# Two transformer layers on one core: one table of constants, rows spread by products with ones, an eighth weight buffer, and an up product of 512 columns

## The chip, the core and the metric

The kernel runs on one core of one Trainium2 chip. Its time is the device time of one execution in microseconds (us); lower is better. The kernel before took 753.24 us, the median of three runs (752.58 to 753.93).

## The reference

256 tokens with 1024 features go through two different layers, everything in float32. Cut to what matters:

```python
# first layer
mod = silu(c) @ w_ada + b_ada                      # 1024 -> 6 x 1024
sh_m, sc_m, gt_m, sh_f, sc_f, gt_f = split(mod, 6)
h = rmsnorm(x, norm_mix_g) * (1 + sc_m) + sh_m
q, k, v, f_logit, u = split(h @ w_in)              # 8 heads of 64; u has 512 columns
log_f = log_sigmoid(f_logit + b_fgate)             # forget gate of each head
attn = softmax(q @ k / 8 + F[t] - F[s], causal) @ v    # F = cumsum(log_f)
pool = (trailing_mean(u, 2 | 4 | 8 | 16) - u) @ w_pool * pool_scale
x = x + gt_m * (concat(attn, pool) @ w_out)
h = rmsnorm(x, norm_ffn_g) * (1 + sc_f) + sh_f
# router: the best of 4 groups, then the best 2 of its 8 experts
x = x + gt_f * moe(h)                              # 32 SwiGLU experts, 1024 -> 256 -> 1024
x = rmsnorm(x, norm_final_g)
# second layer
u = rmsnorm(x, norm1_g) @ w_in_2                   # 5632 columns
o_sb = stick_breaking_attention(...)               # 8 heads
o_hg = hgrn2(...)                                  # gated recurrence, 4 heads, chunks of 64
x = x + (g_a * (o_sb @ w_o_sb) + g_b * (o_hg @ w_o_hg)) @ w_out_2
a = square(relu(rmsnorm(x, norm2_g) @ w_ff1))      # up, 1024 -> 4096
x = x + a @ w_ff2                                  # down, 4096 -> 1024
out = rmsnorm(x, final_g)
```

## The kernel before

**Stages.** The order of the work of each engine is written out by hand, in one function for each engine and stage: the mixer (attention and pooling of the first layer), the MoE, the hybrid layer and the feed-forward. `sp_mixer`, `pe_mixer`, `act_mixer`, `dve_mixer` are the mixer's on SyncE, TensorE, ScalarE and VectorE, and so on. Engines wait for each other by counters: `e.wait_ge(*at(name))` waits until the step called `name` is done, `loaded(n)` until the small load `n` has landed, `landed(i)` until weight piece `i` has.

**Weights.** All large weights go through one list of 1 MB pieces of 128 x 2048 floats, which SyncE loads in the order of the list over one DMA queue. `sp_load(e, upto)` (L440) issues the pieces up to a number, `sp_piece` (L462) one of them, after waiting until the piece that had the same buffer before is used up (`freed`); `sp_small` (L465) issues a small load. SyncE works in order: a piece that waits holds up all loads behind it. Each piece has a buffer of the `ring` by the table `slot`: seven ordinary buffers `raw0` to `raw6` in turn, and at some times other memory. E0 is the first piece of the experts, which is loaded into X, the buffer of the input x, and so waits until TensorE has turned x (`("x0", "turned", 3)`). `first` is the list of buffers of the first experts' pieces, `turns` that of those after, `ends` that of the last. The pieces from E1 on are those of the hybrid layer, and 162 is the first of the feed-forward. The pieces of the modulation are ahead of E0: `quarter` pieces (`in_w_ada_q`) first, then `ai[(b, k)]`, half k of block b of `w_ada`, 512 of the 6144 columns each.

**Products in three parts.** The activations and the weights of the mixer, the hybrid layer and the feed-forward are split into a high and a low part that TensorE multiplies at its fast rate. ScalarE makes the high part of a weight piece (`whi`, L486), VectorE the low one (`wlo`, L503); XH and XL are those of the activations, `n1` to `n4` the normalised inputs. Each product is then three, and all products are issued by one line (L423):

```python
def mm3(e, o, l, r, start, stop):
    mm(e, o, l[0], r[0], start, False)
    mm(e, o, l[0], r[1], False, False)
    return mm(e, o, l[1], r[0], False, stop)
```

`feature_major` runs it over weights (stationary, 128 x 128) and all 256 tokens: output 128 columns x 256 tokens, two of them in one PSUM bank. The experts use the unsplit weights.

**The mixer.** The two halves of x are turned early, q, k and v follow as their pieces land. `dve_quarter` makes the first two modulation vectors from quarter pieces and writes the modulated input XT. The band matrices (`bands`, 4 x 128 x 384) are the trailing means as a product. `pe_ada(b)` sums a modulation block over the partitions by a product with a matrix of ones (1/32 from block 6 on). Blocks 10 and 11 are gt_f; they are summed in the midst of the x1 products, and VectorE adds them to GTF, the bias b_ada loaded as 128 equal rows. `pT` takes the turned attention weights (L991), `late` is the causal mask.

**MoE.** `pe_moe` first keeps TensorE busy with products of no use (`pe_awake`), waits for the router's choice (`mask`), and then runs the experts in quarters y: gather, gate and up, down, combine. norm_final_g is loaded as 128 equal rows into GTM (`fin`).

**Feed-forward.** `pe_ff` goes through 8 blocks of 512 hidden columns. Block j is the up product (`feature_major`, two banks of 4 to 7) and then the down product of block j - 1 (`pe_ff2`, 96 products of 512 columns). ScalarE takes relu of the two halves (L2387), VectorE multiplies it by the PSUM bank (L2428), which makes the square, ScalarE and VectorE split that into FH and FL. In VectorE's queue the squaring stands between the low parts of the weight pieces.

The functions that the diff touches, with what calls them:

Of the kernel before, what the change touches and what calls it, by code (L numbers as in the profile page):

```python
# [9 lines left out]
NR = 7  # L10
NS = 4

CONSTS = [("ident", 128), ("o32", 128), ("eps", 1), ("su", 128), ("ones", 128), ("neg", 256), ("maskA", 8), ("sel8", 8),
          ("iota1", 64), ("desc", 8), ("ui", 128), ("negst", 128), ("hgm", 320), ("reset", 256)]
NCONST = sum(n for _, n in CONSTS)
NFIRST = 257
NSOON = NFIRST + 528


def const_table():  # L20
# [5 lines left out]
    t["ui"] = -1.0 * (p >= f)  # L26
    t["o32"] = np.full((128, 128), 1.0 / 32)
    t["ones"] = np.ones((128, 128))
    t["neg"] = np.concatenate([np.zeros((128, 128)), np.where(f <= p, 0.0, -1e30)], 1)
    t["negst"] = np.where(p < f, 0.0, -1e30)  # L30
# [4 lines left out]
    t["eps"] = np.full((128, 1), 1e-6)  # L35
    def pairs(l, f):
# [4 lines left out]
    t["hgm"] = np.concatenate([pairs(5, f) | pairs(6, f), p == own] + [pairs(l, own) for l in range(5)], 1)  # L41
    t["reset"] = np.broadcast_to((np.arange(256) % 64 != 0), (128, 256))
    return np.ascontiguousarray(np.concatenate([np.asarray(t[n], np.float32) for n, _ in CONSTS], 1))


def band_table():
# [3 lines left out]
    for w in (2, 4, 8, 16):  # L50
        cnt = np.minimum(t + 1, w)
        b = np.where((s <= t) & (s > t - w), 1.0 / cnt, 0.0) - (s == t)
        out.append(np.concatenate([b[0:128], b[128:256, 128:256]], 1))
# [54 lines left out]
def build(nc, a, out):  # L108
# [3 lines left out]
    with root:  # L112
# [17 lines left out]
        cst = sb("cst", [128, NCONST])  # L130
        C, o_ = {}, 0
        for name, n in CONSTS:
            C[name] = cst[:, o_:o_ + n]
            o_ += n
        sb("gap2", [128, 32])
# [4 lines left out]
        XH = tensors(both)("XH", [128, 8, 256], fr)  # L140
        XL = tensors(both)("XL", [128, 8, 256], fr)
# [3 lines left out]
        cc = sb("cc", [128, 8])  # L145
        ce = sb("ce", [128, 8])
        cact = sb("cact", [128, 8])
        gcol = sb("gcol", [128, 4, 8])
        badc = sb("badc", [128, 48])
# [10 lines left out]
        lbr = sb("lbr", [128, 2, 4])  # L160
        lb = sb("lb", [128, 4])
        nbg = sb("nbg", [128, 16])
        hng = sb("hng", [128, 4])


        sb("gap1", [128, 120])
# [3 lines left out]
        bfg = t1("bfg", [128, 8])  # L170
        wf = t1("wf", [128, 8, 32])
        psc = t1("psc", [128, 4])
        crep = t1("crep", [128, 8, 32])
        t1("gap3", [128, 48])
# [15 lines left out]
        pT = [t1(f"pT{i}", [128, 384]) for i in range(2)] + [xn[:, 0, 384 * i:384 * i + 384] for i in range(2)]  # L190
# [10 lines left out]
        acc = [t1(f"acc{i}", [128, 512]) for i in range(2)]  # L201
        p1.close()
        WR, WS = [GTM[:, 288 * i:288 * i + 288].rearrange("p (a b) -> p a b", a=8) for i in range(2)]
        RB, RS = GTM[:, 576:612], GTM[:, 612:648]
# [38 lines left out]
        p2.close()  # L243

# [4 lines left out]
        ta = tensors(p3a)  # L249
        xn2 = ta("xn2", [128, 2, 1024])  # L250
        hgk = ta("hgk", [128, 4, 256])
# [21 lines left out]
        RQ = ta("rqrow", [128, 256])[:, :]  # L273
        p3a.close()
# [63 lines left out]
        ring = [r[:, :] for r in raw] + [GT[:, :]] + [x[:, :] for x in early] + [flat(X[:, :, :]), flat(G[1][:, :, :]), flat(ym[:, :, :])]  # L338
        HL, EARLY = NR + 2 * NS, len(raw)
        XP, GP, YP = EARLY + 4, EARLY + 5, EARLY + 6  # L340
        fixed = {qi[(k, f)]: EARLY + 2 * (f - 1) + k for f in (1, 2) for k in range(2)}
        slot, use, earlier, in_slot, last_exp = [], [], [], {}, {}
        taken = 0
        for i in range(NP):
            if i == E0:
                last = [(taken + k) % NR for k in range(NR)]
# [10 lines left out]
            else:  # L357
                k = (taken if i < E0 else i) % NR
# [8 lines left out]
        small = {n: sem(f"ld_{n}") for n in ("c", "first", "cst", "later", "badc", "g", "x", "wf", "bfg", "bands", "pw", "psc", "gtf",  # L367
# [2243 lines left out]
```

## Time and profile before

| | |
|---|---|
| median of three runs | 753.24 us (752.58 to 753.93) |
| profiled execution: own time | 752.74 us |
| its span, from the first to the last instruction | 750.9 us |
| mean granted TensorE clock | 0.969 |
| busy: TensorE, VectorE, ScalarE, GpSimd | 91%, 49%, 39%, 6% of the span |
| read from HBM | 208.32 MB, mean 279 GB/s |

In the rows, PE is TensorE (PEld its loading of weights), DVE VectorE, ACT ScalarE, POOL GpSimd, SP SyncE with SPq its queue of issues; L423 is line 423 of the kernel. Times are in us from the start of the span. "a<-b,c" names the output and the inputs; buffer numbers are left out, so `raw` is any of the raw buffers. What stands in brackets is the idle time of the engine ahead of the instruction and what ended it.

### The profile page before, as it was taken

What the parts mean: (1) busy time and instruction counts of PE and PEld (TensorE: products, weight loads), DVE (VectorE), ACT (ScalarE), POOL (GpSimd) and SP (SyncE); (2) the same over time, 40 slices, a digit from 0 to 9 for tenths busy, and PEclk for the clock granted to TensorE, in tenths of its full rate; (3) what the DMA queues carried; (4) which work ended last, traced back from release to release, by engine and by line L of the source; (5) the groups of instructions that cost most, each with busy time, mean ns of one, the idle gap of its engine ahead of it and who ended that gap; (6) DMA issues with size and microseconds to landing.
All of it is one profiled execution on the core that took longest, in us unless ns stands there. A gap on an engine that the chain in (4) does not pass through costs nothing.

```text
span 750.9 us, 12901 instructions
## 1 busy us (share of the span) xinstructions
PE 685.9 (91%) x5426; PEld 527.3 (70%) x5426; DVE 365.0 (49%) x577; ACT 289.6 (39%) x423; POOL 48.8 (6%) x84
## 2 busy tenths in 40 slices
PE   3999999999968678677999999999999999999996
PEld 3987878853312122123999989998989899998895
DVE  3667871431110100104867987645875654555543
ACT  4245440241111010004676542668266544344532
POOL 0000000000000000000048750000000000000000
PEclk9999999999988697979999999999999999999999
DMA  8999999999999999999954534430554545664001
GB/s 354 405 414 417 356 425 424 428 425 426 427 427 427 425 427 426 425 425 423 356 194 149 204 124 171 158 112 7 219 206 160 216 150 196 224 224 168 1 0 57
DMA packets 31438, 210.27 MB, mean 280 GB/s; under 512 B 4624, under 2 KB 5008, under 8 KB 6544
## 3 DMA queue, kind: packets, MB, share of 16 engines
q1 hardware_dynamic: 31376, 209.38, 69.1%
q8 instruction: 46, 0.75, 0.4%
q14 instruction: 16, 0.13, 0.0%
HBM read 208.32 MB, written 1.05 MB: 279 GB/s over the span
## 4 chain that ended last, share of the span: by engine, by line
PE 71%; DMA 23%; DVE 2%; SPq 1%; issue 1%; ACT 1%; DVEq 0%
PE psum L423 69%; DMA raw<-in_w_exp 16%; DMA raw<-in_w_in_t 3%; DMA raw<-in_w_in 3%; SPq L465 1%; PE psum L431 1%; DMA raw<-in_w_ada_q 1%; ACT whi L486 0%; DVE X L2461 0%; ACT XT L2408 0%; DVE dT L1001 0%; ACT XH L849 0%; DVE wlo L503 0%; ACT G L1282 0%; DVE xn L991 0%
## 5 line engine op out<-in xcount | busy, mean ns | idle before, releaser
L423 PE MATMUL psum<-XH,whi 128*128 128x256 f32 x736 | 211.3, 287 | 5.3 <-DVE XL L656 2.3
L423 PE MATMUL psum<-XL,whi 128*128 128x256 f32 x736 | 208.2, 283 | 0.0
L423 PE MATMUL psum<-XH,wlo 128*128 128x256 f32 x736 | 208.2, 283 | 0.0
L503 DVE TENSOR_TENSOR wlo<-raw,whi 128x2048 fp32r<-128x2048 f32 (+1 forms) x88 | 168.7, 1957 | 37.4 <-ACT whi L486 37.4
L486 ACT ACTIVATE whi<-raw 128x2048 fp32r<-128x2048 f32 (+1 forms) x79 | 139.3, 1801 | 57.7 <-PE psum L423 37.8
L423 PEld LDWEIGHTS psum<-XH,whi 128*128 128x128 f32 x736 | 141.0, 192 | 10.4 <-issue 5.8
L423 PEld LDWEIGHTS psum<-XL,whi 128*128 128x128 f32 x736 | 141.1, 192 | 0.3
L423 PEld LDWEIGHTS psum<-XH,wlo 128*128 128x128 f32 x736 | 141.0, 192 | 0.0
L423 PE MATMUL psum<-raw,G 128*32 128x512 f32 x456 | 63.4, 675 | 19.4 <-DMA raw<-in_w_exp 11.2
L423 PEld LDWEIGHTS psum<-raw,G 128*32 128x32 f32 x456 | 13.9, 117 | 63.7 <-issue 31.7
L1266 ACT ACTIVATE WT<-psum 128x256 f32<-128x256 f32 x8 | 3.1, 384 | 126.4 <-PE psum L423 92.6
L423 PE MATMUL psum<-whi,FH 128*128 128x512 f32 (+1 forms) x132 | 50.6, 383 | 0.0
L423 PE MATMUL psum<-wlo,FH 128*128 128x512 f32 (+1 forms) x132 | 50.6, 383 | 0.0
L423 PE MATMUL psum<-whi,FL 128*128 128x512 f32 (+1 forms) x132 | 50.5, 383 | 0.0
L423 PE MATMUL psum<-raw,XT 128*32 128x512 f32 x248 | 33.6, 637 | 16.1 <-DMA raw<-in_w_exp 14.6
L1320 DVE TENSOR_TENSOR XT<-XT,psum 128x256 f32<-128x256 f32 x8 | 3.4, 421 | 72.0 <-ACT XT L1271 72.0
L1330 DVE TENSOR_TENSOR ym<-psum,GT 128x512 f32<-128x512 f32 x16 | 11.1, 692 | 52.9 <-PE psum L423 52.9
L1728 POOL TENSOR_TENSOR XT<-xn 128x128 f32<-128x128 f32 x12 | 9.2, 769 | 388.5 <-DVE xn L1991 385.0
L423 PE MATMUL psum<-ym,WT 128*128 128x512 f32 x64 | 32.5, 652 | 0.9 <-DVE ym L1330 0.9
L423 PEld LDWEIGHTS psum<-raw,XT 128*32 128x32 f32 x248 | 6.6, 110 | 37.0 <-DMA raw<-in_w_exp 17.8
L2428 DVE TENSOR_TENSOR af<-af,psum 128x512 f32<-128x512 f32 x16 | 11.0, 687 | 39.1 <-ACT af L2387 39.1
L2387 ACT ACTIVATE af<-psum 128x512 f32<-128x512 f32 x16 | 9.6, 598 | 50.4 <-PE psum L423 50.4
(350 smaller groups left out, 911.2 us busy)
## 6 DMA issues: line engine op xcount, KB each, us to landing
raw<-in_w_exp SPq DMA_DIRECT2D x88, 1024.0 KB, 25.8
raw<-in_w_ff SPq DMA_DIRECT2D x32, 1024.0 KB, 5.2
raw<-in_w_in SPq DMA_DIRECT2D x22, 1024.0 KB, 7.6
raw<-in_w_ada SPq DMA_DIRECT2D x16, 1024.0 KB, 11.3
raw<-in_w_in_t SPq DMA_DIRECT2D x8, 1024.0 KB, 18.1
X<-in_w_exp SPq DMA_DIRECT2D x6, 1024.0 KB, 26.4
raw<-in_w_ada_q SPq DMA_DIRECT2D x4, 1024.0 KB, 17.1
raw<-in_w_out_t SPq DMA_DIRECT2D x4, 1024.0 KB, 11.5
```

What stands on the lines that cost most here:

```text
L423: return e.matmul(o, l, r, start=start, stop=stop, skip_group_check=True)
L431: return e.transpose(o, x, C["ident"][0:p, 0:p])
L465: e.dma_start(dst, src).then_inc(small[name], 16)
L486: e.activation(whi[j % NS][:, x], ring[slot[i]][:, x], ACT.Copy).then_inc(*hi_made(("hi", j), ("hi", j, x.start // 1024)))
L503: e.tensor_tensor(wlo[j % NS][:, x], ring[slot[i]][:, x], whi[j % NS][:, x], ALU.subtract).then_inc(*steps_(("lo", j, x.start // 1024), *[ ...
L1266: e.activation(WT[y % 2][:, :], bank(("w", y))[:, 0:256], ACT.Copy).then_inc(*moe_act(("read", ("w", y)), ("WT", y)))
L1320: e.tensor_tensor(ac[b], sa[b], bank(("gu", y))[:, 256:512], ALU.mult).then_inc(*moe_dve(("read", ("gu", y)), ("act", y)))
L1330: e.tensor_tensor(ym[:, y % 2, cs], bank(("d", y, n))[:, :], GTF[:, cs], ALU.mult).then_inc(*moe_dve(("read", ("d", y, n)), ("y", y, n)))
L1728: e.tensor_tensor(ev[:, :, 1, :], bv[:, :, 1, :], ref, ALU.subtract).then_inc(*hyb_pool())
L2387: e.activation(af[q][:, :], bank((("ff1", j), q))[:, :], ACT.Relu).then_inc(*ff_act(("relu", j, q)))
L2428: e.tensor_tensor(af[q][:, :], af[q][:, :], bank((("ff1", j), q))[:, :], ALU.mult).then_inc(*ff_dve(("read", (("ff1", j), q)), ("square", ...
```

## The change

**Small loads.** All constants that are loaded but the bands, the pair masks and a few rows stand in one `table` of 573 columns (293 KB), that is loaded first, ahead of x. 20 small loads become 9. `ones`, the padded `wf`, the band matrices' zero parts, `RESET`, `UI` and `NEGST` are made on the chip by GpSimd (`pool_mixer` is new, `pool_hybrid` longer), `late` by VectorE out of `su`. The bands are loaded in 320 KB in place of 768 KB and unpacked by GpSimd; VectorE's first `pT` copy waits for that, because they land in the memory of `pT`. The pair masks of the hybrid layer are loaded at its start.

**Weight buffers.** There is one ordinary buffer more (`rawx`) for the mixer's pieces and the first experts' pieces, eight in turn (`cycle`); the pieces up to `ai[(8, 1)]`, one more than before, are issued ahead of the piece that waits for X.

**Rows.** b_ada of gt_f and norm_final_g are loaded as one row of 4 KB each, and spread over the partitions by a product with ones. For gt_f (`pe_gate_row`, `act_gate_row`) this moves from the mixer into the start of the MoE, in the place of awakening products; for norm_final_g it is done in quarters 4 and 5 of the experts. `act_ada` scales by 1/32, so one matrix of ones serves all.

**Up product.** XH and XL stand side by side in XB, and the high part of the weights is multiplied by both in one product of 512 columns; the low part by XH in one of 256. A block's output takes four banks. ScalarE copies the half that holds whi x XL, VectorE adds the other half, and takes max(0, s) x s.

```diff
+TABLE = [("ident", 128), ("eps", 1), ..., ("su", 128), ("c", 8), ("badc", 48), ("g", 32), ..., ("rb", 36), ("wf", 64)]
...
-        XH = tensors(both)("XH", [128, 8, 256], fr)
-        XL = tensors(both)("XL", [128, 8, 256], fr)
+        XB = tensors(both)("XB", [128, 2, 8, 256], fr)
+        XH, XL = XB[:, 0, :, :], XB[:, 1, :, :]
...
+        cycle = list(range(NR)) + [EARLY + 7]
...
-                last = [(taken + k) % NR for k in range(NR)]
+                last = [cycle[(taken + k) % len(cycle)] for k in range(len(cycle))]
...
-                k = (taken if i < E0 else i) % NR
+                k = cycle[taken % len(cycle)] if i < E0 else i % NR
...
+        def pe_gate_row(e, banks, b):
+            p = banks.take(e, ("ada", b))
+            e.wait_ge(*loaded("gtf"))
+            mm(e, p[:, :], ones[0:1, :], GTF[0:1, 512 * (b % 2):512 * (b % 2) + 512], True, False)
+            e.wait_ge(*at(("acc", b)))
+            mm(e, p[:, :], ones[:, :], acc[b % 2][:, :], False, True).then_inc(*moe_pe(("ada_sum", b), ("accread", b)))
+
+        def act_gate_row(e, b):
+            e.wait_ge(*at(("ada_sum", b)))
+            e.activation(GTF[:, 512 * (b % 2):512 * (b % 2) + 512], bank(("ada", b))[:, :], ACT.Copy).then_inc(
+                *moe_act(("read", ("ada", b)), ("mod", b)))
...
         def sp_mixer(e):
-            sp_small(e, "c", cc[:, :], a["c_t"])
+            sp_small(e, "table", cst[:, :], a["table"])
             sp_small(e, "x", X[:, :, :], a["x"][0].rearrange("(t p) d -> p t d", p=128))
-            sp_small(e, "first", cst[:, 0:NFIRST], a["consts"][:, 0:NFIRST])
-            sp_small(e, "badc", badc[:, :], a["b_ada_cols"])
-            sp_small(e, "g", gcol[:, :, :], a["g_cols"])
-            sp_load(e, 12)
-            sp_small(e, "wf", wf[:, :, :], a["w_f"])
-            sp_small(e, "bfg", bfg[:, :], a["b_fgate"][0:1, :].broadcast_to([128, 8]))
-            sp_small(e, "cst", cst[:, NFIRST:NSOON], a["consts"][:, NFIRST:NSOON])
             sp_load(e, 16)
             e.wait_ge(*at(("freed", qi[(0, 2)])))
-            sp_small(e, "bands", bands[:, :, :].rearrange("p a b -> p (a b)"), a["bands"])
+            sp_small(e, "bands", band_parts[:, 0:640], a["bands"])
             sp_small(e, "pw", pw[:, :, :], a["w_pool_t"])
-            sp_small(e, "psc", psc[:, :], a["pool_scale_cols"])
             sp_load(e, 24)
-            sp_small(e, "later", cst[:, NSOON:], a["consts"][:, NSOON:])
             e.wait_ge(*at(("freed", qi[(0, 1)])))
             sp_small(e, "wr", WR, a["w_router"])
-            sp_small(e, "rb", RB, a["b_router"][0:1, :].broadcast_to([128, 36]))
-            sp_small(e, "gtf", GTF, a["b_ada"][0:1, 5120:6144].broadcast_to([128, 1024]))
-            sp_load(e, ai[(8, 0)])
+            sp_small(e, "gtf", GTF[0:1, :], a["b_ada"][0:1, 5120:6144])
+            sp_load(e, ai[(8, 1)])
             sp_piece(e, E0)
...
+        def pool_mixer(e):
+            e.memset(ones[:, :], 1.0).then_inc(*mix_pool("ones"))
+            e.memset(acc[1][:, 0:256], 0.0).then_inc(*mix_pool())
...
+            e.tensor_copy(wf[:, :, 0:8], C["wf"].rearrange("p (a b) -> p a b", a=8)).then_inc(*mix_pool("wf"))
+            e.wait_ge(*at(("freed", qi[(0, 2)])))
+            e.memset(bands[:, :, 144:256], 0.0).then_inc(*mix_pool())
+            e.wait_ge(*loaded("bands"))
+            parts = band_parts[:, 0:640].rearrange("p (a b) -> p a b", a=4)
+            e.tensor_copy(bands[:, :, 256:384], parts[:, :, 0:128]).then_inc(*mix_pool())
+            e.tensor_copy(bands[:, :, 16:128], parts[:, :, 16:128]).then_inc(*mix_pool())
+            e.tensor_copy(bands[:, :, 0:16], parts[:, :, 128:144]).then_inc(*mix_pool())
+            e.tensor_copy(bands[:, :, 128:144], parts[:, :, 144:160]).then_inc(*mix_pool("bands"))
...
-            e.tensor_scalar(late[:, 0:128], C["neg"][:, 128:256], -1.0, None, ALU.mult).then_inc(*mix_dve())
-            e.tensor_scalar(late[:, 128:384], C["neg"], -1.0, None, ALU.mult).then_inc(*mix_dve("late"))
+            e.memset(late[:, 128:256].bitcast(fp), 0.0).then_inc(*mix_dve())
+            for o in (0, 256):
+                e.tensor_scalar(late[:, o:o + 128], C["su"], 1e30, None, ALU.mult).then_inc(*mix_dve("late"))
...
-                    for b in (10, 11):
-                        pe_ada(e, Banks([5 + 2 * (b % 2)]), b)
...
+            elif h == 0:
+                e.wait_ge(*at("bands"))
             e.tensor_copy(pT[h % 4][:, :], bank(("pt", h))[:, 0:384]).then_inc(*mix_dve(("read", ("pt", h)), ("pT", h)))
...
         def pool_hybrid(e):
             moe_ended(e)
+            e.memset(RESET[:, :], 1.0).then_inc(*hyb_pool())
...
+            e.tensor_scalar(UI[:, :], C["su"], 1.0, None, ALU.subtract).then_inc(*hyb_pool("ui"))
...
+            e.tensor_scalar(NEGST[:, :], UI[:, :], 1e30, None, ALU.mult).then_inc(*hyb_pool("negst"))
...
-                        e.activation(af[q][:, :], bank((("ff1", j), q))[:, :], ACT.Relu).then_inc(*ff_act(("relu", j, q)))
+                        e.activation(af[q][:, :].rearrange("p (a b) -> p a b", a=2), up_pair(q)[:, :, 256:512], ACT.Copy).then_inc(
+                            *ff_act(("small", j, q)))
...
-                        e.tensor_tensor(af[q][:, :], af[q][:, :], bank((("ff1", j), q))[:, :], ALU.mult).then_inc(
-                            *ff_dve(("read", (("ff1", j), q)), ("square", j, q)))
+                        e.tensor_tensor(s, s, p[:, :, 0:256], ALU.add).then_inc(
+                            *ff_dve(*[("read", (("ff1", j), n)) for n in (2 * q, 2 * q + 1)]))
+                        e.wait_ge(*ff_dve.last())
+                        e.scalar_tensor_tensor(out=af[q][:, :], in0=af[q][:, :], scalar=0.0, in1=af[q][:, :], op0=ALU.max,
+                                               op1=ALU.mult).then_inc(*ff_dve(("square", j, q)))
...
+        def pe_up(e, banks, j):
...
+                    mm(e, p[:, :], h[:, w], XB[:, :, c, :], c == 0, False)
+                    i = mm(e, p[:, 0:256], l[:, w], XH[:, c, :], False, c == 7)
...
-                    feature_major(e, banks, fj(1, j), "n4", ff_pe, ("ff1", j))
+                    pe_up(e, banks, j)
```

## Rows read from the trace of the kernel before

**Rows 1.** The page: its head and parts 1 and 2 (40 equal slices).

```profile
span 750.9 us, 12901 instructions
...
PE 685.9 (91%) x5426; PEld 527.3 (70%) x5426; DVE 365.0 (49%) x577; ACT 289.6 (39%) x423; POOL 48.8 (6%) x84
...
GB/s 354 405 414 417 356 425 424 428 425 426 427 427 427 425 427 426 425 425 423 356 194 149 204 124 171 158 112 7 219 206 160 216 150 196 224 224 168 1 0 57
```

**Rows 2.** The chain that ended last, in order: start, us, what.

```profile
3.40 6.38 DMA raw<-in_w_ada_q
...
11.90 0.33 SPq L462
...
20.43 22.75 DMA raw<-in_w_in_t
...
46.41 17.23 PE psum L423 x126
...
328.89 20.67 DMA raw<-in_w_in
...
566.13 172.81 PE psum L423 x1116
```

**Rows 3.** Timeline of SyncE's issues: start, us, queue, line.

```profile
1.18 0.42 SPq L465 DMA_DIRECT2D X<-in_x  x1
...
30.04 0.33 SPq L465 DMA_DIRECT2D bands<-in_bands  x1
...
79.63 0.33 SPq L462 DMA_DIRECT2D X<-in_w_exp  x1
```

**Rows 4.** DMA issues in the stretches of the issues named: size, us to landing.

```profile
X<-in_x SPq DMA_DIRECT2D x1, 1024.0 KB, 5.1
...
raw<-in_w_ada_q SPq DMA_DIRECT2D x1, 1024.0 KB, 25.8
...
bands<-in_bands SPq DMA_DIRECT2D x1, 768.0 KB, 22.3
...
X<-in_w_exp SPq DMA_DIRECT2D x1, 1024.0 KB, 5.6
...
GT<-in_norm_final_g SPq DMA_DIRECT2D x1, 512.0 KB, 11.0
```

**Rows 5.** Timeline of TensorE and VectorE in the mixer.

```profile
42.55 0.36 PE L423 MATMUL psum<-XH,whi 128*128 128x256 f32 x1 [0.64 <-DVE wlo L503]
...
46.41 0.38 PE L423 MATMUL psum<-XH,whi 128*128 128x256 f32 x1 [0.75 <-DVE XL L656]
...
40.77 0.23 DVE L883 TENSOR_SCALAR late<-cst 128x128 fp32r<-128x128 f32 x1 [5.21 <-DMA cst<-in_consts]
...
75.29 1.01 DVE L991 COPY pT<-psum 128x384 f32<-128x384 f32 x2
```

**Rows 6.** Timeline of TensorE in the feed-forward, down products and then up.

```profile
596.98 0.39 PE L423 MATMUL psum<-wlo,FH 128*128 128x512 f32 x1
...
598.57 0.39 PE L423 MATMUL psum<-whi,FL 128*128 128x512 f32 x1
598.79 0.28 PE L423 MATMUL psum<-XH,whi 128*128 128x256 f32 x1
...
601.19 0.28 PE L423 MATMUL psum<-XH,wlo 128*128 128x256 f32 x1
```

**Rows 7.** Timeline of VectorE in the feed-forward.

```profile
588.72 0.69 DVE L2428 TENSOR_TENSOR af<-af,psum 128x512 f32<-128x512 f32 x1 [1.85 <-ACT af L2387]
...
591.91 6.70 DVE L503 TENSOR_TENSOR wlo<-raw,whi 128x2048 fp32r<-128x2048 f32 x3 [1.12 <-ACT whi L486]
```

**Rows 8.** Timeline of GpSimd and VectorE in the hybrid layer.

```profile
385.78 0.40 POOL L1729 TENSOR_TENSOR XT<-xn 128x128 f32<-128x128 f32 x1
...
386.14 2.45 POOL L1728 TENSOR_TENSOR XT<-xn 128x128 f32<-128x128 f32 x1
...
385.86 4.87 DVE L503 TENSOR_TENSOR wlo<-raw,whi 128x2048 fp32r<-128x2048 f32 x2 [0.79 <-ACT whi L486]
```

More of the change, by code:

```diff
@@ L11 @@
 NS = 4
[L13 to L17, printed above, removed]
+TABLE = [("ident", 128), ("eps", 1), ("maskA", 8), ("sel8", 8), ("iota1", 64), ("desc", 8), ("su", 128), ("c", 8), ("badc", 48),
+         ("g", 32), ("psc", 4), ("bfg", 8), ("lb", 8), ("bg", 16), ("hng", 4), ("rb", 36), ("wf", 64)]
+NTABLE = sum(n for _, n in TABLE)
 def const_table():
@@ L129, in build @@
         raw += [sb(f"raw{NR + i}", [128, 2048]) for i in range(2 * NS)]
-        cst = sb("cst", [128, NCONST])
+        cst = sb("cst", [128, NTABLE])
         C, o_ = {}, 0
-        for name, n in CONSTS:
+        for name, n in TABLE:
             C[name] = cst[:, o_:o_ + n]
             o_ += n
-        sb("gap2", [128, 32])
+        ones = sb("ones", [128, 128])
         X = sb("X", [128, 2, 1024])
@@ L243, in build @@
         p2.close()
+        apart.close()
         p3 = ExitStack()
@@ L366, in build @@
         raw_landed = [sem(f"raw_landed{i}") for i in range(len(ring))]
-        small = {n: sem(f"ld_{n}") for n in ("c", "first", "cst", "later", "badc", "g", "x", "wf", "bfg", "bands", "pw", "psc", "gtf",
-                                             "fin", "wr", "rb", "lb", "bg", "hng", "fg")}
+        small = {n: sem(f"ld_{n}") for n in ("table", "x", "bands", "pw", "gtf", "fin", "wr", "pairs", "fg")}
         out_stored = [sem(f"out_stored{i}") for i in range(2)]
@@ L767, in act_mixer @@
                 if t == 0:
-                    e.wait_ge(*loaded("first"))
+                    e.wait_ge(*loaded("table"))
                 act_stat(e, t, loaded("x"), mix_act, "n1")
@@ L1008, in pe_mixer @@
             pe_quarter(e, ab, 0)
-            e.wait_ge(*loaded("first"))
+            e.wait_ge(*loaded("table"))
             pe_turn(e, vb, xn, 0, mix_pe, "n1")
@@ L1040, in pe_mixer @@
             p = ab.take(e, "cum")
+            e.wait_ge(*at("ones"))
             e.wait_ge(*at("lf"))
@@ L1340, in dve_route @@
             most, seen = [r8[i][:, 0, :] for i in range(2)], r8[2][:, 0, :]
-            e.wait_ge(*loaded("later"))
+            e.wait_ge(*loaded("table"))
             e.wait_ge(*at("n2rs"))
@@ L1529, in pe_down, with pe_awake @@
                 x.then_inc(*moe_pe(("freed", i), *[("down", y, n)] if f else []))
-        def pe_awake(e, n, before):
-            e.wait_ge(*at(("read", before)))
-            e.wait_ge(*loaded("later"))
+        def pe_awake(e, p, n):
             for i in range(n):
-                mm(e, ps[1][:, :], C["ident"], cst[:, NCONST - 512:], True, True)
+                mm(e, p[:, :], C["ident"], cst[:, 0:512], True, True)
         def pe_combine(e, y, n):
@@ L2032, in dve_hybrid @@
                 e.wait_ge(*at(("on_turned", hd)))
-                e.wait_ge(*loaded("hng"))
+                e.wait_ge(*loaded("table"))
                 e.wait_ge(*at(("g2", "out", 1)))
@@ L2467, in dve_bias, with up_pair @@
                 *ff_dve(("last", "part" if t else "bias", t)))
+        def up_pair(q):
+            return psum[:, 512 * (4 + 2 * q):512 * (6 + 2 * q)].rearrange("p (a b) -> p a b", a=2)
+        def pe_up(e, banks, j):
+            jj = fj(1, j)
+            for n in range(4):
+                p = banks.take(e, (("ff1", j), n))
+                for c in range(8):
+                    if n == 0:
+                        e.wait_ge(*at(("n4", "ready", c // 2)))
+                        if c % 4 == 0:
+                            e.wait_ge(*at(("lo", jj + c // 4)))
+                    h, l = whi[(jj + c // 4) % NS], wlo[(jj + c // 4) % NS]
+                    w = slice(512 * (c % 4) + 128 * n, 512 * (c % 4) + 128 * n + 128)
+                    mm(e, p[:, :], h[:, w], XB[:, :, c, :], c == 0, False)
+                    i = mm(e, p[:, 0:256], l[:, w], XH[:, c, :], False, c == 7)
+                i.then_inc(*ff_pe(*[(("ff1", j), "mm", n // 2)] if n % 2 else [], *[("wread", jj), ("wread", jj + 1)] if n == 3 else []))
         def pe_ff(e):
```

195 lines of the change are left out of this document (103 added, 92 removed).

## The prediction

> **What bounds the kernel now.** I read the page's head first [rows 1]: TensorE is busy for 91% of a span of 750.9 us, and the transfer rate stands at about 427 GB/s, one 1 MB weight piece each 2.45 us, through the first nineteen slices (357 us) but for a few; after that it falls to half and less. So there are two halves with different limits, and the chain of waits [rows 2] says where they meet. Its last DMA piece in the first half is in_w_in, issued at 328.89 us and landed 20.67 us later, at 349.56 us: the first weight piece of the hybrid layer, that stood in a full queue. From 566.13 us on, the chain is 172.81 us of matrix products in a row. The reader is to see this: the hybrid layer starts when the DMA queue has delivered everything ahead of its first piece, and from there TensorE decides. Time is won in the first half only if that piece lands earlier, and in the second only if the products take less.
>
> The queue is not full all along. The first five slices, up to 94 us, show 354 to 417 GB/s [rows 1]. What happens there is seen in the issue times and the landings together [rows 3, 4]: the expert piece that goes into X is issued at 79.63 us and lands after 5.6 us, where pieces in a full queue took 20 to 26 us. The queue had run empty, because the piece may be issued only after X has been turned by TensorE, and everything behind it in SyncE's queue waits too. So the stream after 85.2 us hangs on TensorE's progress at 79.6 us, not on the bytes sent before. That chain of products starts at 46.41 us [rows 2].
>
> **The start.** x lands at 1.18 + 5.1 = 6.28 us [rows 3, 4] and the first weight piece at 3.40 + 6.38 = 9.78 us [rows 2]: 3.50 us, of which 2.45 are the piece; the three small loads between them cost 1.05 us. The table (573 columns, 293 KB) goes ahead of x; at 427 GB/s it takes 0.7 us, while x has 2.6 us of latency in its 5.1. I take it as hidden there, 0.7 us at worst. So all pieces of the start come 1.05 us sooner.
>
> Behind the piece issued at 11.90 us, landed at 11.90 + 25.8 = 37.70 us [rows 2, 4], stand wf, bfg and cst, and then the piece that lands at 20.43 + 22.75 = 43.18 us [rows 2]: 5.48 us less 2.45 make 3.03 us for the three. They go: that piece lands 4.1 us sooner.
>
> TensorE cannot use all of it. Before 46.41 us its gaps are 0.64 us (for wlo, which VectorE made late because it had sat 5.21 us for cst) and 0.75 us (for XL, the end of that piece's split) [rows 5]. Both causes go. With the earlier start its chain comes 1.05 + 0.64 + 0.75 = 2.4 us sooner. Bounds: 0, if one wait that I do not see takes the place of these, and 4.1.
>
> **The buffer and the order of issue.** One buffer more lets each piece wait for the one eight before it, but the X piece waits for TensorE whatever the buffers: it lands at 85.2 - 2.4 = 82.8 us. What the eighth buffer and the moved limit (ai[(8, 1)]) bring is that one 1 MB piece more has been sent before that stop, in time in which the queue was empty: 2.45 us. Behind it the norm_final_g load shrinks from 512 KB [rows 4] to 4 KB: 1.2 us at 427 GB/s. bands, cst and gtf shrink too (1.1, 1.1 and 1.2 us by their sizes), but ahead of the stop: they only make the queue empty sooner. That is the choice in this sum: I count no byte that was sent before 80 us. lb, bg and hng are 14 KB: nothing.
>
> The first piece of the hybrid layer so lands 2.4 + 2.45 + 1.2 = 6.0 us sooner. For that the experts must free their buffers in time. The second use of X is issued 2.4 us sooner with TensorE, and a little more, since the products for the two gate rows go out of the mixer; one more buffer puts 2.45 us between. After 190 us the pieces again wait 20 us in the queue (as in the piece at 328.89 us), and that cover holds.
>
> **The gate and norm rows.** Four products of 512 columns at the start of the MoE take the place of three awakening ones; there TensorE only waits for the router. The two for norm_final_g and ScalarE's copies fall where the pieces set the pace. Without this cover they would cost about 1 us each. I count 0.
>
> **GpSimd.** It gets some ten operations. It makes bands out of a load that lands at 30.04 + 22.3 = 52.3 us [rows 3, 4], about 47 us after the change; an operation on 128x128 took 0.40 us, but 2.45 us where VectorE made wlo [rows 8]. Even five of 2.45 us end by 60 us, and VectorE's probs copy, which now waits for them, starts at 75.29 us [rows 5]. Queued behind that copy is all of VectorE, so this would be felt, but 13 us lie between. Rows 8 show GpSimd waiting for VectorE; the reverse they don't show. I bound it from 0 to 1.6 us (a 128x512 copy as four of 0.40 us) for the mixer and to 0.8 us at the hybrid start, where two operations read SBUF, and take 0, since VectorE has idle time after that. The Trainium skill (SBUF — State Buffer, "Who interferes with whom") says that whichever of the two starts first keeps the shared ports and the other blocks fully, so that VectorE may wait too; by that rule the sum would lose up to those 1.6 + 0.8 us.
>
> **The up product.** Now 8 x 4 x 8 = 256 times three products of 256 columns; then 256 times one of 512 and one of 256. From start to start, 20 steps of 256 columns take 2.40 us (598.79 to 601.19), 0.120 each; 7 steps of 512 take 1.59 us (596.98 to 598.57), 0.227 each, and the step from the last of 512 to the first of 256 takes 0.22 [rows 6]: the change from one kind to the other costs nothing. Two of 256 take 240 ns, one of 512 takes 227: 13 ns x 256 = 3.3 us less. Bounds: 0, if columns from two stretches of XB cost as two instructions; 5.1 us, if each step of 512 that a 256 follows takes the 0.22 us of that change: 20 ns x 256. The Trainium skill (TensorE: Matmul & The Clock Gate, "Back-to-back issue gap") puts the fixed part of a product at about 2.5 ns on top of its columns; by that the merge would save an estimated 256 x 2.5 ns = 0.6 us, but the rows here show 13.
>
> The price is on VectorE: squaring takes two operations (0.69 us each as [rows 7] shows for af) where it took one. Now, behind an up product, the second low part is ready at 591.91 + two thirds of 6.70 = 596.4 us [rows 7] and the next up product starts at 598.79 us: 2.4 us of cover, 0.69 of it used. I count 0.
>
> **Sum.** 752.74 us (this execution's own time, 1.84 above its span) - 6.0 - 3.3 = 743.4 us. The median of the runs shown is 753.24, half a microsecond more; I leave the prediction at 743.4.
>
> **Rivals.** First: TensorE's chain does not start sooner. Against it are the two gaps with their causes [rows 5]; for it, that much has to arrive together. Then 2.45 + 1.2 + 3.3 = 7.0 us: 745.8. Second: the saved bytes come through after all, because the turning of X comes earlier than I think (up to 4.1 us) and half of what the fifth slice loses does not recur (356 instead of 427 GB/s over 18.8 us are 3.1 us): 4.1 + 2.45 + 1.2 + 1.5 + 3.3 = 12.5 us: 740.2. Third: the merged product saves nothing (240 ns): 6.0 us, 746.7; beside it stands the skill's 2.5 ns rule named above. Fourth: no change to speak of: the experts' buffers come free too late, the queue runs empty again near 150 us and gives the first half's gain back, and the merge brings 0 to 1.5 us: 751.2 to 752.7. For it: the second use of X (issued when the first expert piece is done) is close; against it, the extra buffer. Fifth, slower: the longer squaring delays the low parts of the next up product. It decides from 1.7 us beyond my 0.69; each microsecond after that costs 7 us in the eight rounds, so with 4 us of delay the layer takes about 11 us more than the 9.3 gained: some 754.5. Against it: rows 7, where VectorE has idle time around each step.
>
> **How the numbers follow.** Forecast (741.5 to 745) 0.48; first rival 0.17; second 0.16; third 0.09; fourth 0.06; fifth 0.04. 0.2% of 753.24 is 1.5 us, about what this kernel's runs (752.58 to 753.93) can tell from no change. The fourth is "same", the fifth "slower", all others "faster": 0.90, 0.06, 0.04. The range goes from 739.5, inside the second rival, to 747.3, past the third.
>
> **What would show it.** Right: X's expert piece landing near 83 us after one more ada piece; in_w_in landing near 343.5 us; TensorE from 44 us on without a gap; the up product's steps of 0.227 and 0.12 us, the feed-forward chain 3.3 us shorter. Wrong: a wait of VectorE for bands or of TensorE for ones or wf; new queue gaps near 150 us; an idle TensorE before up products; 512-column steps of 0.24 us.

## The result: faster, by about half of what was forecast

The changed kernel took 748.46 us (median of seven runs, 746.63 to 750.07), the kernel before in the same place 752.80 (751.61 to 753.93): a ratio of 0.9941 (0.9926 to 0.9955). Forecast were 743.4 us and a range from 739.5 to 747.3; the gain is 4.3 us and not 9.3, and the time lies outside the range.

The profiled execution took 746.63 us, the fastest of the seven. Its page, to set against [rows 1]:

```profile
span 744.8 us, 12414 instructions
...
PE 687.9 (92%) x5172; PEld 514.5 (69%) x5172; DVE 375.3 (50%) x592; ACT 291.5 (39%) x427; POOL 55.0 (7%) x96
...
GB/s 372 424 423 365 371 413 425 425 403 427 426 425 428 428 426 426 426 424 427 349 192 161 180 141 168 147 114 8 220 201 167 211 143 213 225 226 169 2 0 57
```

The start is fuller (372 to 424 GB/s in the first three slices), but the fourth is emptier (365 against 417 in [rows 1]; the fifth has 371 against 356), and a new dent stands in the ninth (403, from 149 us on; 425 before). Its chain, to set against [rows 2]:

```profile
24.81 36.61 PE psum L423 x382
...
346.86 4.88 PE psum L423 x28
...
561.92 170.94 PE psum L423 x864
```

From 24.81 us TensorE's products run without a gap for 36.6 us, past the place of the two gaps of [rows 5]. The feed-forward chain starts 4.21 us sooner and is 1.87 us shorter: together the 6.1 us between the two profiled executions. SyncE's timeline, against [rows 3]:

```profile
77.41 0.33 SPq L462 DMA_DIRECT2D X<-in_w_exp  x1
...
152.52 0.33 SPq L462 DMA_DIRECT2D X<-in_w_exp  x1
...
320.91 0.33 SPq L462 DMA_DIRECT2D raw<-in_w_in  x1
```

and the DMA issues at these three moments (size, us to landing), against [rows 4]:

```profile
X<-in_w_exp SPq DMA_DIRECT2D x1, 1024.0 KB, 5.7
...
X<-in_w_exp SPq DMA_DIRECT2D x1, 1024.0 KB, 5.6
...
raw<-in_w_in SPq DMA_DIRECT2D x1, 1024.0 KB, 23.6
```

The X piece is issued 2.2 us sooner, as forecast (2.4). The first hybrid piece lands at 320.91 + 23.6 = 344.5 us, 5.0 us sooner and not 6.0. The row to look at is the middle one: the second use of X is issued at 152.52 us and lands after only 5.6 us. The queue was empty, or nearly so: this is the place that rival four named. In the kernel before, the same piece was issued at 153.42 us, so it is 0.9 us sooner where the prediction had 2.4 "and a little more", and it landed after 7.4 us:

```profile
X<-in_w_exp SPq DMA_DIRECT2D x1, 1024.0 KB, 7.4
```

### The profile page after: what moved, and what is told of

The parts are those of the page before. It is cut to its first block, busy times and chain, and to the rows that moved or that the text cites. A ratio compares the mean times of both kernels' runs of the same rounds, so it can differ in the third digit from the quotient of the medians.

```text
span 744.8 us, 12414 instructions
## 1 busy us (share of the span) xinstructions
PE 687.9 (92%) x5172; PEld 514.5 (69%) x5172; DVE 375.3 (50%) x592; ACT 291.5 (39%) x427; POOL 55.0 (7%) x96
## 3 DMA queue, kind: packets, MB, share of 16 engines
HBM read 206.20 MB, written 1.05 MB: 278 GB/s over the span
## 4 chain that ended last, share of the span: by engine, by line
PE 75%; DMA 21%; DVE 1%; ACT 1%; issue 1%; SPq 0%; DVEq 0%
PE psum L423 74%; DMA raw<-in_w_exp 18%; DMA early<-in_w_ada_q 3%; PE psum L431 2%; DVE X L2500 0%; SPq L462 0%; ACT XT L2443 0%; DVE dT L1010 0%; ACT XB L859 0%; ACT G L1292 0%; DVE xn L1000 0%; DVE XB L2144 0%; DVE XT L1319 0%; ACT XB L1901 0%; SPq L465 0%
## 5 line engine op out<-in xcount | busy, mean ns | idle before, releaser
L423 PE MATMUL psum<-XB,whi 128*128 128x256 f32 (+1 forms) x1216 | 267.2, 309 | 2.4 <-DVE XB L661 1.9
L423 PEld LDWEIGHTS psum<-XB,whi 128*128 128x128 f32 x1216 | 197.4, 191 | 18.4 <-issue 2.9
L423 PE MATMUL psum<-XB,wlo 128*128 128x256 f32 x736 | 207.5, 282 | 0.0
L423 PEld LDWEIGHTS psum<-XB,wlo 128*128 128x128 f32 x736 | 140.3, 191 | 0.2
L423 PE MATMUL psum<-whi,XB 128*128 128x512 f32 x128 | 42.4, 399 | 0.0
L423 PEld LDWEIGHTS psum<-whi,FL 128*128 128x128 f32 x132 | 24.8, 188 | 5.0
L423 PEld LDWEIGHTS psum<-whi,FH 128*128 128x128 f32 x132 | 24.8, 188 | 5.0
L423 PEld LDWEIGHTS psum<-wlo,FH 128*128 128x128 f32 x132 | 24.8, 188 | 4.7
L423 PEld LDWEIGHTS psum<-whi,XB 128*128 128x128 f32 x128 | 24.0, 188 | 5.8 <-issue 0.4
```

The costliest lines, as they stand in the source:

```text
L423: return e.matmul(o, l, r, start=start, stop=stop, skip_group_check=True)
```

## What stands at 150 us

TensorE at the start of the MoE in this execution:

```profile
139.12 1.12 PE L423 MATMUL psum<-GT,ones 1*128 1x512 f32 x2
140.17 1.13 PE L423 MATMUL psum<-acc,ones 128*128 128x512 f32 x2
141.22 1.12 PE L423 MATMUL psum<-GT,ones 1*128 1x512 f32 x2
142.27 1.70 PE L423 MATMUL psum<-acc,ones 128*128 128x512 f32 x2
143.77 3.05 PE L423 MATMUL psum<-cst 128*128 128x512 f32 x4
146.65 0.30 PE L423 MATMUL psum<-MK,cst 128*128 128x32 f32 x2
```

and VectorE's last step of the router's choice there:

```profile
143.17 0.22 DVE L1396 TENSOR_TENSOR MK<-MK,r 128x64 f32<-128x64 f32 x1
```

The same place in the kernel before, the products of no use, the ranking and VectorE's last step:

```profile
142.95 4.54 PE L423 MATMUL psum<-cst 128*128 128x512 f32 x10
147.48 1.27 PE L423 MATMUL psum<-MK,cst 128*128 128x32 f32 x10
...
147.11 0.23 DVE L1384 TENSOR_TENSOR MK<-MK,r 128x64 f32<-128x64 f32 x1
```

The mask is ready at 143.4 us, 3.9 us sooner than before (147.34 us, and the ranking followed at 147.48). But the ranking (MK) starts at 146.65 us: TensorE is still busy with the gate rows and with two products of no use. The latter take 3.05 us for two; before, five of them took 4.54 us. The granted clock says why (window, length, busy times, then clock, DMA share, GB/s):

```profile
139.00:141.00 2.00, 2.00 (x6) 0.66 (x5) 1.34 (x10) 1.93 (x5) 0.00 (x0) 1.00 1.01 426
141.00:143.00 2.00, 2.00 (x5) 0.68 (x5) 1.83 (x12) 1.48 (x3) 0.00 (x0) 0.92 1.01 418
143.00:145.00 2.00, 2.00 (x4) 0.91 (x3) 1.69 (x4) 0.69 (x2) 0.00 (x0) 0.50 1.00 422
145.00:147.00 2.00, 2.00 (x7) 0.87 (x6) 0.00 (x0) 0.00 (x0) 0.00 (x0) 0.72 1.03 434
```

The clock falls to 0.50 (1.2 GHz) although TensorE is busy for all of these 8 us. In the kernel before it stood at 1.00 from 100 to 200 us.

**Theory.** The gate rows, above all the two products over one row (`1*128`), take TensorE's clock away just when the ranking is due; the second use of X is issued late, the queue runs empty behind it, and a part of what the first half had won is given back, in some executions more than in others. **Rivals.** The experts' end (their last products at half clock) or the feed-forward varies; the eighth buffer brings less than thought; the longer squaring costs time.

## The experiments

Each kernel was timed beside the kernel before; 1 to 4 were timed together, and so were 5 to 8 and 9 to 11. In brackets stands the ratio to the kernel before, with its 95% interval.

**1. after_again.** The changed kernel, unchanged, for a second profile.

> The changed kernel once more, for a second profile: its runs went from 746.6 to 750.1 us, and the profiled one was the fastest. Theory A (the queue of expert pieces is at its limit behind the start of the MoE): a profile of an execution near 748.5 us shows more than the 1.2 us lost between landings at 155 to 170 us, 2 to 3 us of it, and the first hybrid piece at 345.5 to 347 us. Theory B (the end of the experts): the landings are as in the first profile, and the 2 us are lost where the last products of the experts run at half clock, 337 to 347 us. If the feed-forward varies instead, its chain is longer than 170.9 us.

748.54 us against 753.41 (0.9929, 0.9915 to 0.9943). The profiled execution took 747.31 us. Theory A holds: the clock is at 0.51 already from 141 us, the second use of X is issued at 154.13 us, the queue loses some 2.2 us between the landings at 155 and 170 us (1.2 in the first profile), and in_w_in lands at 345.63, 1.1 us later than in the first profile.

**2. up_only.** The kernel before with the up product of the change.

```diff
-        XH = tensors(both)("XH", [128, 8, 256], fr)
-        XL = tensors(both)("XL", [128, 8, 256], fr)
+        XB = tensors(both)("XB", [128, 2, 8, 256], fr)
+        XH, XL = XB[:, 0, :, :], XB[:, 1, :, :]
...
-                    feature_major(e, banks, fj(1, j), "n4", ff_pe, ("ff1", j))
+                    pe_up(e, banks, j)
```

> The kernel before with the up product alone changed (one product of 512 columns over XH and XL, one of 256, copy, sum and square). By the steps read from the changed kernel's trace (0.2356 and 0.1179 us against three of 0.1202: 7.1 ns x 256) 1.8 us less: about 751.0. By the prediction's 13 ns, 3.3 us less: 749.5. If the longer squaring costs time, no less than 752.8.

751.27 us against 753.41 (0.9973, 0.9962 to 0.9983): 2.1 us, by the interval 1.3 to 2.9. The feed-forward chain is 171.30 us, 1.5 less. The size read from the steps holds; the forecast's 3.3 does not; no cost of the longer squaring is seen.

**3. no_up.** The changed kernel with the old up product and squaring (experiment 2 backwards).

> The changed kernel with the old up product and the old squaring: all of the first half's change and none of the second's. If the two halves add up and the up product is worth 1.8 us, it is 1.8 us over the changed kernel, 2.5 us under the kernel before, about 750.3; if it is worth 3.3 us, 751.8.

750.34 us (0.9950, 0.9937 to 0.9964): the two halves of the change add up. Its profiled execution (750.94 us) shows a lower clock than both profiles of the changed kernel. It is at 0.50 from 141 to 149 us, the ranking starts at 150.11 us, the second use of X is issued at 155.98, and in_w_in lands at 347.76.

**4. no_awake.** The changed kernel without the two products of no use ahead of the ranking.

```diff
             p = Banks([3]).take(e, "rank")
-            pe_awake(e, p, 2)
             e.wait_ge(*at("mask"))
```

> The changed kernel without the two products of no use (pe_awake) ahead of the ranking. Theory A: the ranking starts at about 144 to 145 us and no longer at 146.65, the second use of X is issued 2 us sooner, the queue loses nothing at 155 to 170 us, and the time falls by 1 to 2.5 us. Rival: TensorE's clock is at its lower level for longer because it did less, the gather and the first expert take longer, and the time is the same or up to 1 us more.

747.26 us (0.9921, 0.9906 to 0.9937), 1.3 us under after_again, timed with it; the intervals overlap. The ranking starts at 144.30 us, although the clock still falls to 0.50 (143 to 149 us), and the second use of X is issued at 151.94 us, 0.6 and 2.2 us sooner than in the two profiles of the changed kernel.

**5. full_row.** As no_awake, and the bias row goes through a product over 128 rows that selects row 0.

```diff
-            mm(e, p[:, :], ones[0:1, :], GTF[0:1, 512 * (b % 2):512 * (b % 2) + 512], True, False)
+            mm(e, p[:, :], C["ident"][:, 0:1].broadcast_to([128, 128]), GTF[:, 512 * (b % 2):512 * (b % 2) + 512], True, False)
```

> As no_awake (no product of no use ahead of the ranking), and the bias row of gt_f is spread by a product over all 128 rows with a selecting column in place of a product over one row: the same columns and the same result. Theory: the products over one row, which use one row of the array, are what lets TensorE's clock fall at 139 to 143 us; then the granted clock stays at 1.00 from 139 to 147 us, the ranking starts at about 143.5 us, the second use of X is issued at 149.5 to 150.5 us, and the time is 746 to 746.8 us with less spread. Rival: the narrow products before them (36 columns) let it fall whatever follows; then the clock is at 0.5 from 141 to 149 us as in no_awake, and the time is that of no_awake, 747.3.

746.10 us (0.9918, 0.9905 to 0.9931). TensorE's timeline:

```profile
139.03 1.10 PE L423 MATMUL psum<-GT,cst 128*128 128x512 f32 x2
139.97 1.02 PE L423 MATMUL psum<-acc,ones 128*128 128x512 f32 x2
140.82 1.02 PE L423 MATMUL psum<-GT,cst 128*128 128x512 f32 x2
141.68 1.02 PE L423 MATMUL psum<-acc,ones 128*128 128x512 f32 x2
143.55 0.38 PE L423 MATMUL psum<-MK,cst 128*128 128x32 f32 x2 [0.85 <-DVE MK L1396]
```

and two of the same windows:

```profile
143.00:145.00 2.00, 1.45 (x11) 1.42 (x12) 1.83 (x5) 0.44 (x2) 0.00 (x0) 1.00 1.06 446
145.00:147.00 2.00, 1.78 (x10) 1.05 (x9) 1.90 (x8) 0.00 (x0) 0.00 (x0) 1.00 0.98 414
```

The same columns in the same place, and the clock stays at 1.00, although TensorE now even stands idle for 0.85 us. The ranking waits for the mask and for nothing else. The second use of X is issued at 149.48 us, and in_w_in lands at 343.77 us, 5.8 us sooner than before; the forecast had 6.0. Beside contig (7), timed with it and with the changed kernel's start of the MoE, it is 2.9 us faster, with intervals apart. That is the worth of both edits together. Against no_awake it is 1.2 us in the medians, and the intervals overlap: that the row lets the clock fall is shown, what the row alone costs in this kernel is not.

**6. gate_mixer.** The gate rows' products back in the mixer, VectorE copies, five products of no use.

> The changed kernel with the products of the gate rows back in the mixer, where the kernel before had them (behind the second x1 product, VectorE copies), and five products of no use ahead of the ranking as before. Theory: the place of the gate rows and the clock behind it lose what the first half had won; then the clock stays at 1.00, the mask comes some 2 us later than 143.4, the ranking starts right behind it, the second use of X is issued at about 151.3 us in every execution, and the time is 746.5 to 747, 1.5 to 2 us under the changed kernel. Rival (the prediction's: the gate rows cost nothing where they are): the mixer is longer by 1.9 us and the time is 748.5 to 750.4.

748.42 us (0.9949, 0.9936 to 0.9961). My expectation missed: I had priced the two sums only (1.88 us before), but four products went back, and in the midst of the mixer they too were slow:

```profile
123.34 1.12 PE L423 MATMUL psum<-GT,ones 1*128 1x512 f32 x2
124.39 1.12 PE L423 MATMUL psum<-acc,ones 128*128 128x512 f32 x2
125.45 1.12 PE L423 MATMUL psum<-GT,ones 1*128 1x512 f32 x2
126.50 2.05 PE L423 MATMUL psum<-acc,ones 128*128 128x512 f32 x2
```

Behind the second one-row product the clock is at 0.64 and 0.51 (windows 126 to 130 us). Ahead of the first stand products of 256 columns here, so the fall does not need the narrow products (36 columns) that run ahead of the gate rows at 139 us. The mask comes at 149.1 us, the second use of X is issued at 155.24. So it is no clean return to the kernel before; it shows the clock fall in a second place, and again a late in_w_in behind a late X.

**7. contig.** XH and XL interleaved, so that the 512 columns lie in one stretch.

```diff
-        XB = tensors(both)("XB", [128, 2, 8, 256], fr)
-        XH, XL = XB[:, 0, :, :], XB[:, 1, :, :]
+        XB = tensors(both)("XB", [128, 8, 2, 256], fr)
+        XH, XL = XB[:, :, 0, :], XB[:, :, 1, :]
```

> The changed kernel with XH and XL interleaved by chunk, so that the 512 columns of the up product are one stretch of memory. Theory: the two stretches cost the 7 to 8 ns by which these steps (0.2356 us) are longer than the down product's (0.227); then the steps are 0.227, the feed-forward chain is 1.5 to 2 us shorter than 171.3, and the time is 747. Rival: the change of weights or of width between the products costs them; then steps and time are the changed kernel's, 748.5.

749.03 us (0.9952, 0.9939 to 0.9964), the steps as in the changed kernel (0.236 and 0.118 us in both). The two stretches cost nothing; that theory falls.

**8. buf7.** The changed kernel without the eighth buffer.

```diff
-        cycle = list(range(NR)) + [EARLY + 7]
+        cycle = list(range(NR))
...
-            sp_load(e, ai[(8, 1)])
+            sp_load(e, ai[(8, 0)])
```

> The changed kernel with seven ordinary buffers and the limit ahead of the X piece as before, so without the eighth buffer alone. By the prediction's sum the buffer is worth one piece, 2.45 us: 751.0, with in_w_in landing 2.45 us later. Rival: the stretch behind the start of the MoE, where the buffers come free late, decides; then the buffer is worth less than 1 us (748.5 to 749.3), or, if without it the queue runs empty for longer there, more than 2.45.

750.58 us (0.9969, 0.9957 to 0.9980): 2.0 us over after_again, with intervals apart, and 1.6 over contig, timed with it, with intervals that just overlap. In the profiled executions, with the second use of X issued as late as in no_up (155.75 and 155.98 us), in_w_in lands at 350.02 in place of 347.76: 2.3 us later, about the one piece of 2.45 us that was forecast.

**9. grouped.** As full_row, and each output block takes its eight products of 512 columns first, then its eight of 256.

```diff
...
                     mm(e, p[:, :], h[:, w], XB[:, :, c, :], c == 0, False)
+                for c in range(8):
+                    l = wlo[(jj + c // 4) % NS]
+                    w = slice(512 * (c % 4) + 128 * n, 512 * (c % 4) + 128 * n + 128)
                     i = mm(e, p[:, 0:256], l[:, w], XH[:, c, :], False, c == 7)
```

> As full_row, and the up product takes, for each output block, first its eight products of 512 columns and then its eight of 256, where the changed kernel alternates. Theory: the alternation costs 5 ns a pair (0.2350 and 0.1167 us against 0.227 and 0.120 for products of one width behind each other); then the feed-forward chain is 256 x 5 ns = 1.3 us shorter than 171.3, about 170.0, and the time is 744.8. Rival: the 512 columns of XB take 0.235 us in any order; then the chain is 171.3 or longer and the time is that of full_row, 746.1.

744.97 us (0.9895, 0.9877 to 0.9913). The up product of the changed kernel, alternating (first lines), and of grouped (last lines):

```profile
598.77 0.40 PE L423 MATMUL psum<-XB,whi 128*128 128x512 f32 x1
599.01 0.28 PE L423 MATMUL psum<-XB,wlo 128*128 128x256 f32 x1
...
601.95 0.40 PE L423 MATMUL psum<-XB,whi 128*128 128x512 f32 x1
```

```profile
593.25 1.98 PE L423 MATMUL psum<-XB,whi 128*128 128x512 f32 x8
595.07 1.11 PE L423 MATMUL psum<-XB,wlo 128*128 128x256 f32 x8
596.02 1.32 PE L423 MATMUL psum<-XB,whi 128*128 128x512 f32 x5
```

Alternating, nine pairs take 601.95 - 598.77 = 3.18 us, 0.353 each. Grouped, eight pairs take 596.02 - 593.25 = 2.77 us, 0.346 each. The feed-forward chains, of full_row (first line) and of grouped:

```profile
560.35 171.30 PE psum L423 x864
...
561.28 169.91 PE psum L423 x866
```

By medians grouped is 1.1 us under full_row and 1.3 under bands_whole (10), timed with it, whose interval overlaps. The chain is the firmer number: 1.4 us shorter than full_row's 171.30, 1.0 shorter than the 170.9 that bands_whole and the first profile of the changed kernel show. So the alternation of the two widths costs 4 to 7 ns a pair: 4 to 5 by the chains (1.0 and 1.4 us over 256 pairs), 7 by these steps. Which part of TensorE needs them stays open.

**10. bands_whole.** As full_row, but the bands are loaded whole (768 KB), without GpSimd's unpacking.

> As full_row, with the band matrices loaded whole (768 KB in place of 320), as in the kernel before, and without GpSimd's unpacking and VectorE's wait for it. By the prediction's choice (no byte sent ahead of the X piece counts, since the queue runs empty there) the time is that of full_row, 746.1, and the queue only stands empty for 1.07 us less between the landings at 70 and 83 us. Rival: the bytes count, and the time is 747.2; or the unpacking costs VectorE time, and it is less than 746.1.

746.29 us (0.9910, 0.9894 to 0.9926) against full_row's 746.10: bytes that are sent ahead of the X piece do not count, and the unpacking costs nothing. That the two do not merely cancel is seen in the issues of X, at 77.39 and 149.46 us, where full_row has 77.43 and 149.48.

**11. one_row_awake.** The kernel before, its products of no use over one row.

```diff
-                mm(e, ps[1][:, :], C["ident"], cst[:, NCONST - 512:], True, True)
+                mm(e, ps[1][:, :], C["ident"][0:1, :], cst[0:1, NCONST - 512:], True, True)
```

> The kernel before, with its six products of no use at the start of the MoE over one row in place of 128, the same columns. Theory (one-row products let the clock fall): the granted clock falls to 0.5 between 143 and 150 us, the products last beyond the mask at 147.34 us, the ranking starts up to 4 us late, and the time is 1 to 3 us over the kernel before. Rival: the clock follows only whether TensorE is busy; then it stays at 1.00 and the time is the kernel before's.

757.54 us against 753.25 (1.0065, 1.0045 to 1.0084): 4.3 us slower, more than expected. TensorE's timeline:

```profile
143.72 5.80 PE L423 MATMUL psum<-cst 1*128 1x512 f32 x10
149.45 2.34 PE L423 MATMUL psum<-MK,cst 128*128 128x32 f32 x10
```

and three windows of it:

```profile
143.00:145.00 2.00, 2.00 (x11) 1.34 (x11) 0.89 (x6) 1.71 (x6) 0.00 (x0) 1.00 1.05 442
145.00:147.00 2.00, 2.00 (x6) 0.90 (x5) 1.90 (x13) 1.70 (x4) 0.00 (x0) 0.97 0.98 414
147.00:149.00 2.00, 2.00 (x3) 0.43 (x2) 1.89 (x6) 0.00 (x0) 0.00 (x0) 0.50 1.04 438
```

Nothing of the change is in this kernel but the one row, TensorE is busy throughout, and the clock falls. It stays at 0.50 through the gather as well (windows up to 157 us), the second use of X is issued at 158.46 us and in_w_in lands at 352.69.

**12. grouped_late.** As grouped, but the first output block alternates.

> As grouped, but the very first output block of the feed-forward alternates as the changed kernel does, since in grouped its eight products of 512 columns ran into VectorE's last parts of XL and the chain began 0.7 us later, measured from the start of the hybrid layer (561.28 - 347.24 against 560.35 - 347.06 us). Theory: the chain begins 213.3 us behind the start of the hybrid layer again and lasts 170 us; the time is 0.7 us under grouped, 744.3. Rival: TensorE waits for the same parts in another place, and the time is that of grouped, 745.0.

744.53 us against 752.72 (0.9891, 0.9876 to 0.9907). The chain starts 561.18 - 347.92 = 213.26 us behind the hybrid layer and lasts 169.98 us, as expected; the 0.4 us in the medians is within their spread. This version beats both kernels: 8.2 us under the kernel before and, by the ratios, 3 to 4 us under the change.

## Why the prediction was wrong

**The step that failed** is "The gate and norm rows": "there TensorE only waits for the router. ... I count 0." That wait was the cover, and it was measured in the kernel before, where the products of no use had to fill the time until 147.34 us. The change itself took it away: with TensorE 2.2 us ahead and the two sums out of the mixer the mask comes at 143.4 us, while the four products and two of no use need 139.1 to 145.1 us at full clock (4 x 1.05 and 2 x 0.91 us) and up to 150.1 us at half (no_up). In place of nothing, the ranking starts 3.3 to 6.5 us behind the mask (changed kernel and no_up), and the cost is the 2.4 us that full_row gives back. I saw the gate rows leave the mixer and counted it for "a little more", but did not carry the sooner mask through to the place where they went.

**What follows from a late ranking** is read best from profiled executions with eight buffers side by side. Times are of the second use of X (issue) and of in_w_in (landing):

| kernel | clock below 1.00 at 139 to 151 us | X issued | in_w_in landed | whole time |
|---|---|---|---|---|
| full_row | no | 149.48 | 343.77 | 745.42 |
| no_awake | yes | 151.94 | 344.00 | 746.43 |
| changed kernel | yes | 152.52 | 344.54 | 746.63 |
| after_again | yes | 154.13 | 345.63 | 747.31 |
| contig | yes | 154.15 | 346.31 | 748.39 |
| gate_mixer | at 126 to 130 us | 155.24 | 346.66 | 747.99 |
| no_up | yes | 155.98 | 347.76 | 750.94 |

Up to an issue at about 152 us the queue has enough in it; behind that each microsecond comes back nearly whole at in_w_in, give or take 0.7 us (after_again and contig). grouped, bands_whole and grouped_late, issued at 149.5 to 149.6 us, landed at 343.92 to 344.24. (no_up has the old up product, 1.5 us more at the end.) The changed kernel passes that limit by two delays together. At full clock X is issued 5.9 us behind the start of the ranking (143.55 and 149.48 in full_row), so the two products of no use alone would put it at an estimated 145.1 + 5.9 = 151.0 us; the low clock alone puts it at 151.94 (no_awake). Rival four had the right place, the second use of X near 150 us, and too small a chance; its reason, buffers that come free too late, was right, and the low clock and the products of no use together made them late.

**Point by point.** The start: the first weight piece lands at 8.6 us in place of 9.78 (1.17 sooner, 1.05 forecast). TensorE's two gaps [rows 5] are gone, and X is issued 2.2 us sooner (2.4). The buffer is worth 1.6 to 2.3 us (2.45), the bytes ahead of the stop nothing (bands_whole). GpSimd ends the bands at 50 us, 23 us ahead of VectorE's copy; none of its operations lasted longer than 1.03 us there:

```profile
48.22 1.03 POOL L768 COPY bands<-pT 128x448 f32<-128x448 f32 x1
49.19 0.69 POOL L769 COPY bands<-pT 128x64 f32<-128x64 f32 x1
49.83 0.23 POOL L770 COPY bands<-pT 128x64 f32<-128x64 f32 x1
```

The squaring is covered as worked out: with two operations of 0.69 us the second low part is ready at 592.1 us (587.67 and two thirds of 6.70), and the next up product starts at 593.8.

**The up product** was mis-sized: 13 ns x 256 = 3.3 us, measured 1.5 to 1.9 us in the chain and 2.1 in the median. Its mechanism holds: grouped shows the 0.346 us a pair that was priced (0.227 + 0.120). What failed is "the change from one kind to the other costs nothing", taken from one step between long runs of one width (598.57 to 598.79, [rows 6]); where the widths alternate, it costs 4 to 7 ns a pair. Its first bound, two stretches of memory, is not the cause (contig).

**The account.** Of the 5.1 us between forecast and median, full_row gives back 2.4 (748.54 to 746.10; 2.9 beside contig), by its two edits together, and the grouped order 1.1 to 1.6 (746.10 to 744.97 and 744.53). The rest was not tried apart; it is of the size of what separates executions of one kernel: the experts' end below, and gaps in the queue that fall differently each time.

The Trainium skill (TensorE: Matmul & The Clock Gate, "What's actually happening") has the clock set by how busy the engine has been recently. The windows here agree only in part: in the changed kernel TensorE was busy for all of 139 to 147 us and lost its clock (0.50 from 143 to 145 us) with products over one row; in full_row it kept 1.00 with the same columns over 128 rows and an idle 0.85 us behind them.

## What to carry to other kernels

When a change moves work into the shadow of a wait, work out the wait again with the change in it: the same change may shorten it. Spread a row over the partitions with a product that uses all rows (a selecting column over 128 rows) rather than one row of the array, where TensorE's clock matters behind it: here one column broadcast in place of `ones[0:1, :]` kept the full clock. And put products of one width behind each other: price a step by rows of the pattern that you will issue.

## What the runs showed of the hardware

The granted clock fell to 0.50 behind products of one row, with TensorE busy all the time, in all eight profiled executions that have two or more of them in a row or nearly so (six with them at 139 us, gate_mixer at 123, one_row_awake at 144), each at another moment 0 to 4 us behind the first; in the six that have 128 rows there it stayed at 1.00 from 139 to 151 us. One alone is not always enough: the two products for norm_final_g, 27 to 33 us apart, are over one row in eleven of the executions (the first between 229 and 238 us), and each time the clock stayed at 1.00 for the next 10 us. Nor are two always needed: in no_up, buf7, after_again and contig it fell before the second one began. What else it takes is not shown.

Second, at the end of the experts the clock matters once more. In the changed kernel the last but one combine took twice its time:

```profile
340.13 3.75 PE L423 MATMUL psum<-ym,WT 128*128 128x512 f32 x4 [0.91 <-DVE ym L1342]
...
346.75 1.95 PE L423 MATMUL psum<-ym,WT 128*128 128x512 f32 x4
```

There TensorE had waited for pieces from 191 us on in long gaps, and the clock was at 0.59 (340 to 345 us). The hybrid layer then starts 4.1 us behind the landing of in_w_in (348.63 - 344.54) and not 3.3 as before (352.86 - 349.57): 0.8 us. Four of the fourteen profiled executions show 0.7 or 0.8 us of it, two 0.4 or 0.5. In these six the clock was at 0.50 in a part of 336 to 352 us, in the other eight it was not.
